# Branch products of layer 0 as three fp32r products, and VectorE work in another order around them

**Profiler page.** How to read it: one execution, slowest core, us unless ns; L and a number is a source line. 1 busy time by engine, 2 the same in 40 slices (tenths; PEclk the granted TensorE clock), 3 DMA queues, 4 the chain that set the end, 5 groups by cost and what they waited for, 6 DMA issues and landing times.

```text
span 1684.9 us, 33073 instructions
## 1 busy us (share of the span) xinstructions
PE 1603.2 (95%) x14128; PEld 1317.8 (78%) x14128; DVE 912.0 (54%) x1457; ACT 780.8 (46%) x1295; POOL 302.5 (18%) x241
## 2 busy tenths in 40 slices
PE   6999999998899999999999998999998899999997
PEld 3788767777766676888888885987876789899997
DVE  3264455564344558555554225655776356567754
ACT  4332456473343346534434225525666444566652
POOL 0160234322010000111222000211452020012201
PEclk8999999998999999999999999999999999999999
DMA  9753234233862252123324434833413384544553
GB/s 336 185 159 99 95 107 157 73 114 93 276 221 79 75 175 75 54 97 101 100 88 94 113 111 139 256 125 113 131 63 128 94 296 161 198 154 163 178 173 116
DMA packets 230497, 234.41 MB, mean 139 GB/s; under 512 B 5904, under 2 KB 217232, under 8 KB 230352
## 3 DMA queue, kind: packets, MB, share of 16 engines
q1 hardware_dynamic: 210720, 190.09, 34.7%
q0 software_dynamic: 15024, 35.92, 7.8%
q10 hardware_dynamic: 4608, 6.29, 1.1%
HBM read 216.55 MB, written 15.73 MB: 138 GB/s over the span
## 4 chain that ended last, share of the span: by engine, by line
PE 72%; DVE 4%; issue 2%; ACT 2%; DMA 1%; POOL 0%; ACTq 0%; DVEq 0%; POOLq 0%
PE ps L2118 17%; PE ps L2119 16%; PE ps L2120 16%; PE ps L2508 5%; PE ps L2165 2%; PE ps L2365 2%; PE ps L2353 1%; PE ps L2405 1%; PE ps L2141 1%; PE ps L2142 1%; PE ps L2143 1%; PE ps L2327 1%; PE ps L2173 1%; DVE wlo L1472 1%; PE ps L2316 1%
## 5 line engine op out<-in xcount | busy, mean ns | idle before, releaser
L988 ACT ACTIVATE whi<-ring 128x1024 fp32r<-128x1024 f32 (+1 forms) x264 | 274.9, 1045 | 512.2 <-PE ps L2120 467.8
L1472 DVE TENSOR_TENSOR wlo<-ring,whi 128x1024 fp32r<-128x1024 f32 (+1 forms) x264 | 327.4, 1245 | 182.5 <-ACT whi L988 181.9
L2118 PE MATMUL ps<-H,whi 128*128 128x256 f32 (+1 forms) x640 | 215.1, 336 | 1.9 <-DVE wlo L1472 1.8
L2120 PE MATMUL ps<-H,wlo 128*128 128x256 f32 (+1 forms) x640 | 214.9, 336 | 0.0
L2119 PE MATMUL ps<-H,whi 128*128 128x256 f32 (+1 forms) x640 | 214.8, 336 | 0.0
L2118 PE MATMUL ps<-HR,whi 128*128 128x512 f32 (+1 forms) x568 | 203.0, 357 | 3.4 <-DVE wlo L1472 3.4
L2120 PE MATMUL ps<-HR,wlo 128*128 128x512 f32 (+1 forms) x568 | 199.0, 350 | 0.0
L2119 PE MATMUL ps<-HR,whi 128*128 128x512 f32 (+1 forms) x568 | 198.9, 350 | 0.0
L2118 PEld LDWEIGHTS ps<-H,whi 128*128 128x128 f32 x640 | 122.2, 191 | 14.5 <-issue 2.2
L2120 PEld LDWEIGHTS ps<-H,wlo 128*128 128x128 f32 x640 | 122.2, 191 | 12.2
L2119 PEld LDWEIGHTS ps<-H,whi 128*128 128x128 f32 x640 | 122.3, 191 | 12.0
(11 more groups left out here) (351 smaller groups left out, 3076.6 us busy)
## 6 DMA issues: line engine op xcount, KB each, us to landing
ring<-in_ffn_up SPq DMA_DIRECT2D x44, 1024.0 KB, 5.0
ring<-in_w_gate SPq DMA_DIRECT2D x32, 1024.0 KB, 5.7
ring<-in_ada_w SPq DMA_DIRECT2D x32, 1024.0 KB, 5.1
ring<-in_w_in SPq DMA_DIRECT2D x24, 1024.0 KB, 6.6
ring<-in_ffn_down SPq DMA_DIRECT2D x32, 512.0 KB, 3.7
ada<-in_ada_w SPq DMA_DIRECT2D x8, 1024.0 KB, 11.6
WB<-in_w_branch POOLq DMA_DIRECT2D x8, 1024.0 KB, 6.8
ring<-in_w_o SPq DMA_DIRECT2D x8, 1024.0 KB, 5.0
```

What stands on the lines that cost most here:

```text
L988: act.activation(whi[HALF_SLOT[m]][:, 0:kn, :], ring[:, SLOT[raw] % RING, 0:kn, P * half:P * half + P], ACT.Copy).then_inc(hi_done, 1)
L1472: dve.tensor_tensor(wlo[HALF_SLOT[m]][:, 0:kn, :], ring[:, SLOT[raw] % RING, 0:kn, P * half:P * half + P], whi[HALF_SLOT[m]][:, 0:kn, :].b ...
L2118: pe.matmul(o[:, c0:c1], hi[:, i, :], part(0, k), start=(k == 0), stop=False)
L2120: last = pe.matmul(o[:, c0:c1], lo[:, i, :], part(0, k), start=False, stop=(k == kn - 1))
```

**Timings so far.**

| | before |
|---|---|
| median of 3 runs | 1687.19 us (1682.79 to 1688.15) |
| the profiled execution, its own time | 1686.72 us |
| its span | 1684.9 us |
| its mean granted TensorE clock | 0.978 |
| PE busy | 1603.2 us (95%) |
| DVE busy | 912.0 us (54%) |
| ACT busy | 780.8 us (46%) |
| POOL busy | 302.5 us (18%) |
| share of the chain that ended last: PE | 72% |
| of it the fp32r products, L2118, L2119, L2120 | 17%, 16%, 16% |
| of it the branch products, L2508 | 5% |

**Computes.**

```python
def merge_branches(h, ys, w_branch, w_gate, b_gate, w_o):
    gates = jax.nn.sigmoid(h @ w_gate + b_gate)
    acc = gates[..., :D_MODEL] * (ys[0] @ w_branch[0])
    for i in range(1, N_BRANCH):
        acc = acc + gates[..., i * D_MODEL:(i + 1) * D_MODEL] * (ys[i] @ w_branch[i])
    return acc @ w_o
...
        m_l = merge_branches(hl, (ya_l, yb_l, yc_l, yd_l), w_branch[l], w_gate[l], b_gate[l], w_o[l])
        xl = xl + mod_l[2] * rmsnorm(m_l, norm_mix_post[l])
        f_l = conv_ffn(modulate(rmsnorm(xl, norm_ffn_pre[l]), mod_l[3], mod_l[4]), ffn_up[l], ffn_conv[l], ffn_down[l])
```

**Patch.** In layer 0 the branch products become three fp32r matmuls per tile. ScalarE makes the rounded parts of the branch outputs (`YH`) and of the branch weights (`WH`), VectorE the rests (`YL`, and `WL` in the place of `WB`). The place of `YH` and `YL` was that of `X` and of the branch outputs, so the load of `X` moves to the end of the merge, in four pieces; with it the sum of the squares of `X` moves from the last two merge steps into the `w_o` loop, and its ones-product behind the other sums. In the fused norm, VectorE brings the next tile to its normed form before it makes the low part of the present one. In the bidirectional branch's second direction (`d == 1`, both layers) VectorE makes one half of the first gate's weight rest before the first `y1` addition and one after each, in place of three before. In the attention step that shifts the streams (both layers), it makes the weight rests before the shifts, not after.

```diff
+SOURCE_ORDER = [2 * i + x for i in GATE_ORDER for x in range(2)]
+BRANCH_SPLIT = (0,)
...
-        jobs += [("wo", l, j) for j in range(7)] + [("sum", l, 0)] * (l in FUSED) + [("wo", l, 7)]
+        jobs += [("wo", l, j) for j in range(8)]
...
-            jobs += [("sum", l, q) for q in range(1, 4)] + FILL.get(("gap", l, 1), []) + FILL.get(("gap", l, 2), [])
+            jobs += [("sum", l, q) for q in (1, 2, 3, 0)] + FILL.get(("gap", l, 1), []) + FILL.get(("gap", l, 2), [])
...
+                if l in BRANCH_SPLIT:
+                    for i in GATE_ORDER:
+                        pool.wait_ge(mm_done, done_at(("br", l, KT - 1, i)))
+                        pool.dma_start(X[:, 2 * i:2 * i + 2, c0:c1],
+                                       a["xin"][2 * P * i:2 * P * i + 2 * P, c0:c1].rearrange("(k p) t -> p k t", p=P))\
+                            .then_inc(x_back[i], 16)
...
+                def source_hi(n):
+                    act.activation(YH[:, n, c0:c1], YB[:, n, c0:c1], ACT.Copy).then_inc(yh_done, 1)
+
+                def branch_hi(j):
+                    act.wait_ge(wb_in, 16 * (4 * l + j // 2 + 1))
+                    if j > 2:
+                        act.wait_ge(mm_done, done_at(("br", l, j - 3, GATE_ORDER[3])))
+                    act.activation(WH[:, j % 3, :, :], WB[:, j // 2 % 2, :, P * (j % 2):P * (j % 2) + P], ACT.Copy)\
+                       .then_inc(wh_done, 1)
...
+                            if l in BRANCH_SPLIT and (j, i) == (0, GATE_ORDER[0]):
+                                branch_hi(0)
+                                branch_hi(1)
...
-                        if l in FUSED and J >= 2:
-                            n = 4 * (J - 2) + GATE_ORDER.index(i)
-                            if n == 0:
-                                act.wait_ge(x_back, 16 * (l + 1))
-                            if n > 1:
-                                act.wait_ge(x2_added, 7 * FUSED.index(l) + n - 1)
-                            act.activation(XX[:, min(n, 1), c0:c1], X[:, n, c0:c1], ACT.Square).then_inc(x2_ready, 1)
+                        if l in BRANCH_SPLIT:
+                            if i == GATE_ORDER[2] and J < 3:
+                                branch_hi(2 * J + 2)
+                            if READOUT.get((J, i)) == "g2":
+                                for p in range(2):
+                                    emptied(act, ("g2", l, p))
+                                    source_hi(6 + p)
+                            if i == GATE_ORDER[3] and J < 3:
+                                branch_hi(2 * J + 3)
...
-                    first_pass(j // 2)
+                    shift_step = j // 2 == PREP_STEP[l]["shift"]
+                    if not shift_step:
+                        first_pass(j // 2)
                     for t in gates_in_step(l, j // 2):
                         name = ("gate", l) + t
                         split_until(min(half_no(name), half_no(("gate", l) + GATE_TILES[-1]) + 1 - SPLIT) + SPLIT)
+                    if shift_step:
+                        first_pass(j // 2)
...
+                    first_gate = half_no(("gate", l, 0, GATE_ORDER[0]))
                     if d == 1:
-                        split_until(half_no(("gate", l, 0, GATE_ORDER[0])) + SPLIT)
+                        split_until(first_gate + 1)
...
                             ins.then_inc(frees(("y1", l, d, p)), 1)
+                            split_until(first_gate + p + 2)
...
+                def source_lo(n):
+                    dve.wait_ge(yh_done, 8 * BRANCH_SPLIT.index(l) + SOURCE_ORDER.index(n) + 1)
+                    dve.tensor_tensor(YL[:, n, c0:c1], YB[:, n, c0:c1], YH[:, n, c0:c1].bitcast(F32), ALU.subtract)\
+                       .then_inc(yl_done, 1)
+
+                def branch_lo(j):
+                    dve.wait_ge(wh_done, 8 * BRANCH_SPLIT.index(l) + j + 1)
+                    half = slice(P * (j % 2), P * (j % 2) + P)
+                    dve.tensor_tensor(WL[:, j // 2 % 2, :, half], WB[:, j // 2 % 2, :, half],
+                                      WH[:, j % 3, :, :].bitcast(F32), ALU.subtract).then_inc(wl_done, 1)
...
+                    normed(0)
                     for i in range(KT):
-                        normed(i)
-                        if i:
-                            low(i - 1)
-                        else:
+                        if i + 1 < KT:
+                            scaled_out(i + 1)
+                            new_x(i + 1)
+                            normed(i + 1)
+                        low(i)
+                        if i == 0:
                             fill(("gap", l, 2))
-                            scaled_out(1)
-                        if i + 1 < KT:
-                            new_x(i + 1)
-                        if i + 2 < KT:
-                            scaled_out(i + 2)
-                    low(KT - 1)
...
+                        for j in (2 * J, 2 * J + 1) if l in BRANCH_SPLIT else ():
+                            o = job(("br", l, j, i))[:, c0:c1]
+                            f = 8 * BRANCH_SPLIT.index(l)
+                            pe.wait_ge(yl_done, f + 2 * GATE_ORDER.index(i) + 2)
+                            pe.wait_ge(wl_done, f + j + 1)
+                            half = slice(P * (j % 2), P * (j % 2) + P)
+                            for k in (2 * i, 2 * i + 1):
+                                pe.matmul(o, WH[:, j % 3, k, :], YH[:, k, c0:c1], start=(k == 2 * i), stop=False)
+                                pe.matmul(o, WH[:, j % 3, k, :], YL[:, k, c0:c1], start=False, stop=False)
+                                last = pe.matmul(o, WL[:, J % 2, k, half], YH[:, k, c0:c1], start=False, stop=(k > 2 * i))
+                            done(last)
```

More of the change, by code:

```diff
@@ L442, in build @@
         WB = at("WB", 112, [2, KT, SLOT_N])
+        YH = at("YH", 0, [KT, T], F32R)
+        YL = at("YL", 16, [KT, T], F32R)
+        WH = at("WH", 156, [3, KT, P], F32R)
+        WL = at("WL", 112, [2, KT, SLOT_N], F32R)
         ACC = at("ACC", 32, [KT, T])
@@ L556, in build @@
         wb_in = sem("wb_in")
-        x_back = sem("x_back")
+        x_back = [sem(f"x_back{n}") for n in range(4)]
+        yh_done = sem("yh_done")
+        yl_done = sem("yl_done")
+        wh_done = sem("wh_done")
+        wl_done = sem("wl_done")
         ada_in = [sem(f"ada_in{i}") for i in range(FIRST_SLOTS)]
@@ L929, in _ @@
                                 .then_inc(gate_back[jj], 16)
[L930 to L936, removed]
-                    pool.wait_ge(wb_in, 16 * (4 * l + J + 1))
+                    if J == 1 and l not in BRANCH_SPLIT:
+                        pool.wait_ge(x_saved, 16)
+                        pool.dma_start(X[:, :, c0:c1], xsave[:, c0:c1].rearrange("(k p) t -> p k t", p=P))\
+                            .then_inc(x_back[0], 16)
+                    pool.wait_ge(wb_in, 16 * (4 * l + J + 1))
+                if l in BRANCH_SPLIT:
[4 more added lines that the diff above has]
+                            .then_inc(x_back[i], 16)
                 for j in range(FT):
@@ L990, in split_until, with fill @@
                     halves[0] += 1
-            def fill(point):
-                for job in FILL.get(point, []):
+            def fill(point, part=slice(None)):
+                for job in [job for job in FILL.get(point, []) if job[0] == "mod"][part]:
                     if job[0] == "mod":
@@ L1326, in squares @@
                         act.activation(RO[:, p, c0:c1], YB[:, 6 + p, c0:c1], ACT.Square).then_inc(ln_sq, 1)
+                def source_hi(n):
[7 more added lines that the diff above has]
+                if l in BRANCH_SPLIT:
+                    act.wait_ge(ya_ready, 2 * l + 2)
+                    for n in range(len(units) - NBANK, len(units)):
+                        emptied(act, ("PV", l, n))
+                    act.wait_ge(mm_done, done_at(("y23", l, 1, 1)))
+                    for i in GATE_ORDER[:3]:
+                        for n in (2 * i, 2 * i + 1):
+                            source_hi(n)
                 for J in range(4):
@@ L1366, in _ @@
                     for j in range(KT):
+                        act.wait_ge(x_back[j // 2], 16)
+                        if j > 1:
+                            act.wait_ge(x2_added, 7 * f + j - 1)
+                        act.activation(XX[:, min(j, 1), c0:c1], X[:, j, c0:c1], ACT.Square).then_inc(x2_ready, 1)
                         s = filled(act, ("wo", l, j))
@@ L1388, in _ @@
                     act.activation(SQB[:, 5, c0:c1], rt[:, c0:c1], ACT.Exp, scale=-0.5).then_inc(root_ready, 1)
-                    fill(("gap", l, 2))
+                    fill(("gap", l, 2), slice(0, 1))
                     no = 2 * l + 1
@@ L1400, in _ @@
                         act.activation(H2[:, 0, i, c0:c1], OB[:, i, c0:c1], ACT.Copy).then_inc(h_hi, 1)
+                        if i == 0:
+                            fill(("gap", l, 2), slice(1, None))
```

(48 more changed lines are left out.)

**Forecast.** The prediction took TensorE's matmul time to bound layer 0's merge; savings of 11 + 2.5 + 2 + 1 = 16.5 us from 1687 us gave about 1671 us, range 1664 to 1681.

**Effect.** Run time went down by 0.77%.

The changed kernel takes 1673.24 us (median; 1666.64 to 1683.83) against 1686.56 us for the kernel before beside it: 13.3 us less, ratio 0.9923 with a 95% interval from 0.9904 to 0.9943. The profiled execution is one of the quickest, 1666.78 us; its span of 1665.0 us lies 19.9 us under that of the trace before, so the difference of the two traces is larger than that of the medians. Executions of one kernel differ by some 20 us here, mostly by how long TensorE's granted clock stood at half, and one of the kernel before took 3989.66 us, which is left out of the ratio and hardly moves the median.

A forecast was written before the change was run, and what follows sets the result against it.

The forecast's parts named there:

- Fewer passes: Layer 0's merge: 64 f32 branch products become three fp32r matmuls each, taking about 11 us of work off TensorE.
- Splits hidden: Layer 0's merge: some 15 us of added VectorE work, about as much on ScalarE, expected under the gate products.
- The way to the slower side: In-order splits hold up gates and PSUM releases, exposing the added work; ends near 1697 us, chance of slower 0.03.
- Orders of VectorE: Shorter waits: 2 to 3 us at y1 additions in both layers, 2 in attention, about 1 at the fused norm.
- What was gained stays gained: Whole kernel: every saving counted in full towards the total, 16.5 us off 1687 us.
- sum of 16.5 us: Whole kernel: 11 for the matmuls, 2.5 for y1, 2 for attention, 1 for the fused norm.

**Why the prediction was right.**

The change was forecast at 1671 us, within 1664 to 1681, and measured 1673.2. The main cause of the outcome is the one that was named first: in layer 0's merge TensorE has no idle time, and three fp32r matmuls take less time than the one f32 product whose place they take, so that the merge became 11.0 us shorter. By the forecast's terms:

- **Fewer passes, forecast 11 us: right.** The merge went from 146.9 to 135.9 us. With a fourth fp32r product added it took 150.4 us, 14.5 us more than 135.9, just the price of 64 matmuls at 0.227 us: the merge's time is its passes. With the branch split as the only change, the kernel at full clock is 9.4 to 9.6 us shorter.
- **Splits hidden: right.** They cost VectorE 14.8 us and ScalarE 12.8 us, and PE is busy all through the merge. The way to the slower side, splits that hold up gates and PSUM banks, showed nowhere.
- **Orders of VectorE, forecast 5.5 us: mechanisms right, the clock behind the waits left out.** The `y1` wait fell by its 4.5 us, the fused norm's by 1.6 us, and the attention wait of 3.1 us is gone. The three orders alone measured 8.3 us (ratio 0.9951, interval 3.7 to 12.8 us, so 5.5 is not excluded): by the means of the executions half of it, 4.2 us, is less time lost at half clock, which alone is not clear of noise. The traces do show it for the fused norm: the clock stood at half for 6.8 us behind a wait of 3.5 us (3.4 us in one of six), and behind one of 1.7 to 1.9 us it stayed up in four of five. The forecast counted waits alone.
- **What was gained stays gained: assumed without a word, and wrong.** The forecast took every saving over into the total. With the split alone, the three orders as before, the kernel measured only 2.4 and 3.4 us less, not 11. The split makes TensorE's program 160 instructions longer, and in layer 1's recurrence, where small matmuls use instructions up quickly (a block of them is loaded every 3.3 to 6.6 us, against every 23 to 32 us in layer 0's merge), TensorE waits for its next instructions at other places than before, two waits of 2.2 and 1.7 us in place of one of 1.9, with more time at half clock behind them: the last levels of that recurrence's second direction took 37.6 us in one trace and 36.4 in another, in place of 31.7. Filled up by 96 idle instructions, so that the loads fall on the old places, the split measured 12.7 us less than the kernel before (ratio 0.9925), though these levels came down to 34.1 us only; with 160 idle instructions, the kernel before was 6 us slower.

So the sum of 16.5 us came out at 13.3 because two things that the forecast did not have went against each other: falls of the clock that the orders avoid, and waits for instructions that the longer program moves. That they nearly made up for each other is luck; the 11 us of the merge is not. The two parts measured by themselves, 2.4 to 3.4 us for the split and 8.3 us for the orders, add up to 10.7 to 11.7 us, which agrees with 13.3 within their noise. Smaller returns are in the changed kernel's trace: a wait of 1.1 us for the branch weights in layer 1, and 1.0 us more for a weight block of the next modulation. How much of the 33.9 us that the changed kernel takes for the levels in question is due to the place of its loads stays open; with 96 idle instructions it took 33.4 us there and measured 0.9897 of the kernel before, which cannot be told from 0.9923.

The Trainium skill's page "FP8 and Floating Point Precision", section "TensorE Precision Notes", gives f32 four passes through the array. The trace nearly agrees: with four fp32r products the merge took 150.4 us, 3.5 us more than the 146.9 us with f32.

**What to carry to other kernels.**

Where TensorE has no idle time, count its passes and price them from the timeline; where it does wait, look at the granted clock behind the wait too, because a shorter wait can be worth more than its length. After a change that adds or takes away TensorE instructions, compare the waits of later, untouched stages between the traces: a wait that the profile ascribes to "issue" and that moves with the length of the program is a wait for instructions, and idle instructions in an earlier stage can move it again. A gain that the trace shows in its stage but the total does not is best followed stage by stage over the same work.

**What the runs showed of the hardware.**

- Loads of instructions come in blocks of 16,384 bytes, and TensorE's larger unexplained waits in layer 1's second direction stand 256 instructions or multiples of that apart, give or take one. Those, of 1.5 to 3.6 us, end 1.2 to 1.5 us after such a block has landed. The Trainium skill's page "Runtime: NRT & Kernel Launch", section "Instruction fetch mechanics", states blocks of 16 KiB, 256 instructions, and that the cost of crossing their boundary is mostly hidden. The block agrees; hidden it is in the changed kernel's merge, where five blocks were loaded and TensorE had no idle time in 135.9 us, and not in layer 1's recurrence with its 64x32 and 64x64 matmuls.
- Adding 160 instructions that do nothing to the kernel before cost 0.36% (0.14% to 0.58%), by the means 4.3 us of 6.3 as time at half clock.
- Over the 18 executions of the changed kernel the span falls by about 13 us for each 0.01 of mean granted clock (a line fitted through them). The mean of span times clock has a standard error of 0.7 us there and that of the span one of 1.4 us, so that the former tells two kernels apart with less spread.
- In four of the eleven traces (the fused norm's order alone, the three orders alone, the kernel before with 160 instructions, the changed kernel with 96) the clock stood at half for 30.7 us from some 430 us on, in layer 0, with TensorE busy nearly all of it (30.9 of 31 us with the norm's order alone). They reached the merge at 463 to 467 us, the other seven at 451 to 458. What sets it off is not known.
